# The last sum of a decoder step's expert outputs: two turned copies added in PSUM instead of one added row turned

### What does this kernel compute?

```python
act = jax.nn.silu(a) * b * combine[..., None].astype(hid.dtype)
return jnp.einsum('nef,efd->nd', act, w_eout)
...
x = x + g2[:, None, :] * hmoe(h2, w_router_grp, w_router_exp, w_expert_in, w_expert_out)
...
y = rms_norm(x, norm_final_g)
```

### What was edited?

The add on DVE goes, and with it the semaphore `s_ysum`. TensorE waits for the piece's loads themselves. For each chunk of 128 channels it now makes two plain matmuls with the identity as the moving operand in place of one transpose: the first half of `yR` with `start`, the second with `stop`, both into the same columns of the bank, so that PSUM accumulates the sum of the two turned halves. The signal `s_yt` is on the second.

```diff
-        s_ysum, s_yt = sem("out_rows_summed"), sem("out_rows_turned")
+        s_yt = sem("out_rows_turned")
...
             for t in range(4):
-                te.wait_ge(s_ysum, t + 1)
+                te.wait_ge(s_yl[t], 32)
                 for c in range(KD):
-                    m = te.transpose(banks[c][:, RT * t:RT * (t + 1)], yR[0:RT, t, 0, P * c:P * (c + 1)], ident[0:RT, 0:RT])
+                    for r in range(2):
+                        m = mm(banks[c][:, RT * t:RT * (t + 1)], yR[0:RT, t, r, P * c:P * (c + 1)], ident[0:RT, 0:RT],
+                               start=(r == 0), stop=(r == 1))
                     if t == 3:
                         m.then_inc(s_yt, 1)
...
-            for t in range(4):
-                ve.wait_ge(s_yl[t], 32)
-                ve.tensor_tensor(yR[0:RT, t, 0, :], yR[0:RT, t, 0, :], yR[0:RT, t, 1, :], ALU.add).then_inc(s_ysum, 1)
             for c in range(KD):
                 ve.wait_ge(s_yt, c + 1)
                 residual(c, banks[c], 40, s_x2)
```

### Where does the old version spend its time?

How to read it: one execution, slowest core, us unless ns; L and a number is a source line. 1 busy time by engine, 2 the same in 40 slices (tenths; PEclk the granted TensorE clock), 3 DMA queues, 4 the chain that set the end, 5 groups by cost and what they waited for, 6 DMA issues and landing times.

```text
span 908.8 us, 10592 instructions
## 1 busy us (share of the span) xinstructions
PE 748.5 (82%) x3868; PEld 404.8 (45%) x3868; DVE 264.8 (29%) x796; ACT 163.4 (18%) x401; POOL 81.5 (9%) x119
## 2 busy tenths in 40 slices
PE   2999999999999876877789995469978869688634
PEld 2636666555666552434357674333322323222212
DVE  0224323012000696655513214731110111101026
ACT  2012443111000562222210011101110101101002
POOL 0000000023000243000000000110110010110100
PEclk9999999999999899787979997659998999999766
DMA  9958667452450392799989704217999999998151
GB/s 360 399 199 314 237 247 286 173 229 93 160 211 0 135 375 99 256 393 350 353 359 424 316 0 185 58 33 301 425 423 424 421 424 422 425 420 334 61 118 58
DMA packets 51369, 238.57 MB, mean 263 GB/s; under 512 B 8930, under 2 KB 17122, under 8 KB 39090
## 3 DMA queue, kind: packets, MB, share of 16 engines
q1 hardware_dynamic: 42834, 223.93, 62.9%
q0 software_dynamic: 6176, 11.83, 3.8%
q10 hardware_dynamic: 2304, 2.10, 0.7%
HBM read 236.43 MB, written 18.09 MB: 280 GB/s over the span
## 4 chain that ended last, share of the span: by engine, by line
PE 67%; DMA 18%; DVE 9%; issue 3%; ACT 1%; SPq 1%; POOL 0%; POOLq 0%; DVEq 0%; ACTq 0%
PE bank L484 15%; DMA arena<-in_w_ein 15%; PE bank L845 8%; PE bank L457 6%; PE bank L778 4%; PE bank L787 4%; PE bank L865 4%; PE bank L440 2%; PE bank L527 2%; PE bank L738 2%; PE bank L681 2%; PE bank L492 2%; DMA arena<-in_w 1%; PE bank L704 1%; DMA arena<-y_rows 1%
## 5 line engine op out<-in xcount | busy, mean ns | idle before, releaser
L845 PE MATMUL bank<-arena 128*64 128x512 f32 x544 | 138.0, 666 | 33.3 <-DMA arena<-in_w_ein 31.4
L484 PE MATMUL bank<-arena 128*128 128x320 f32 x512 | 141.7, 433 | 0.0
L484 PEld LDWEIGHTS bank<-arena 128*128 128x128 f32 x512 | 95.7, 189 | 45.3 <-issue 6.4
L845 PEld LDWEIGHTS bank<-arena 128*64 128x64 f32 x544 | 42.1, 152 | 118.2 <-issue 84.4
L865 PE MATMUL bank<-arena 128*64 128x512 f32 x272 | 62.1, 598 | 1.4 <-issue 1.4
L1635 DVE COPY arena<-bank 128x512 f32<-128x512 f32 x17 | 11.8, 691 | 162.3 <-PE bank L834 162.3
L457 PE MATMUL bank<-arena 128*128 128x512 f32 x128 | 56.8, 594 | 0.0
L1099 ACT ACTIVATE arena<-bank 128x256 f32<-128x256 f32 x17 | 6.5, 385 | 180.1 <-PE bank L845 180.1
L1761 POOL DMA_INDIRECT y_rows<-arena,rows_of_slots_out x17 | 17.1, 1004 | 231.7 <-DVE arena L1649 231.7
L787 PE MATMUL bank<-arena 128*128 128x320 f32 x128 | 34.8, 432 | 1.5 <-DVE arena L1487 1.5
L457 PEld LDWEIGHTS bank<-arena 128*128 128x128 f32 x128 | 23.4, 187 | 28.5 <-issue 28.3
(11 more groups left out here) (313 smaller groups left out, 889.7 us busy)
## 6 DMA issues: line engine op xcount, KB each, us to landing
arena<-in_w_ein SPq DMA_DIRECT2D x16, 4096.0 KB, 34.2
arena<-in_w_eout SPq DMA_DIRECT2D x16, 2048.0 KB, 24.8
arena<-in_w_ada SPq DMA_DIRECT2D x12, 2048.0 KB, 8.8
arena<-in_w_in SPq DMA_DIRECT2D x10, 2048.0 KB, 10.0
arena<-in_k_pages SPq DMA_DIRECT2D x64, 320.0 KB, 6.5
arena<-in_v_pages SPq DMA_DIRECT2D x64, 320.0 KB, 10.0
arena<-in_cmp_pages SPq DMA_DIRECT2D x48, 128.0 KB, 9.3
arena<-in_win SPq DMA_DIRECT2D x16, 256.0 KB, 5.3
```

Source lines behind the costliest of these rows:

```text
L484: m = mm(banks[c % 4][:, 0:N], ring[q][:, k, P * (c % 4):P * (c % 4 + 1)], hT[:, k, :], start=(k == 0), stop=(k == KD - 1))
L845: m = mm(banks[2 + p % 2][CAP * e:CAP * (e + 1), :], xeT[p % 2][:, k, CAP * e:CAP * (e + 1)], wi2[p % 3][:, e, k, :], start=(k == 0), stop ...
```

### How fast was the old version?

| | us |
|---|---|
| median of 3 runs | 910.62 |
| lowest, highest | 907.68, 911.18 |
| the profiled execution, its own time | 910.62 |
| span of the profiled execution | 908.8 |
| TensorE busy | 748.5 (82%) |
| VectorE busy | 264.8 (29%) |
| ScalarE busy | 163.4 (18%) |

### Did it help?

Run time went up by 1.5%.

The changed kernel takes 922.93 us (median of 4, 920.47 to 924.48) against 909.15 us before (median of 4, 905.51 to 911.18): 13.8 us slower, a ratio of 1.0153 with a 95% interval of 1.0110 to 1.0197, that is 10.0 to 17.9 us. The forecast was 924.5 us in a range of 917 to 928. The profiled execution took 921.98 us, at a span of 920.2.

What follows compares the result with a forecast made beforehand. The tail was taken as bound by the `y_rows` loads, then a serial DVE-paced chain. With TensorE the new bound, its end moves from 899.17 to 913.1: 910.62 + 13.9 = 924.5 us, range 917 to 928.

Steps and rivals of the forecast that it cites:

- What goes: one add of four, 1.23 us: Tail: four DVE adds leave; three hide under waits for loads, only the fourth is on the chain, gaining 1.23 us.
- the rival "not slower": Tail products on TensorE cost one record each at 0.141 us, TensorE keeps up, gain 1.1 us, 909.5 us; chance 0.02.
- What comes: 128 records: L894: 32 transposes become 64 two-record matmuls, 128 records at 0.215 us, 27.5 us without a gap.
- The bounds 0.134 and 0.349: L894, us per record: 0.134 if weight load did not set the pace, 0.349 if load and stream did not overlap.
- The rival in which the columns moved set the pace: L894: columns, not weights, set the pace, 128 x 0.134 = 17.2 us; +3.6 us, 914.2 us; chance 0.02.
- The dear price: L894: by the skill's fourfold rule one matmul costs 0.56 us, 64 cost 36.1 us, kernel about 933 us.
- TensorE from idle to bound: Tail: 6.9 us of TensorE work a piece against 2.79 between landings; first residual at 900.75 instead of 890.05.
- The sums of squares no longer hidden: L900's 16 records wait behind all products, start at 906.55, end at 913.1; before, the end was 899.17.
- The clock: TensorE stays at 0.50, the 1.2 GHz level, over all of L894, argued from its 80 moved columns.
- the rival of a rising clock: Clock rises inside L894's stream: 914 us if by 885.5, 917.2 us if at 892; chance 0.12.
- The total: Whole kernel: +13.9 us, saved add included, on the profiled 910.62 us, giving 924.5 us.

Runs made afterwards that it cites:

- The kernel without the add: Changed kernel with only the old transposes of the first half, second expert's half left out; 18.7 us from first landing to add-and-scale, no whole time given.
- the accumulating transposes: Changed kernel with both products of each chunk in transpose mode, still summed in PSUM; 906.41 us, ratio 0.9978, timed anew 908.64 us, ratio 1.0002.
- the wide run: Changed kernel with 128 instead of 80 columns moved per matmul, still on 80 rows; 921.9 us, ratio 1.0158.
- the split run: Changed kernel with each product cut in two of 64 weight columns, 256 records; 909.74 us in one execution.
- the run with 64 plain products: Kernel before, DVE add kept, its 32 transposes made as plain matmuls with the identity, 64 records; 908.52 us, ratio 1.0003.

### Why was the prediction right, and where it was not?

- **What goes: one add of four, 1.23 us.** Right. The kernel without the add saved 1.2 us behind the last landing, the accumulating transposes 1.1 us, which is also what the rival "not slower" had worked out for one record per product.
- **What comes: 128 records.** Right by the count (x128), and the pace right: 0.213 measured between starts, 0.215 taken from L825. L894 took 27.4 us from its first record to L900's (876.97 to 904.36), forecast 27.5. The bounds 0.134 and 0.349 were both far off; the wide run shows that the pace is not the stream's, the split run that it is that of the load of one 128-column tile. The rival in which the columns moved set the pace took its 0.134 from L799, which moves 36 columns, so that price did not follow from its own condition.
- **The dear price** of 4 x 0.141 us per product would have given 933. Measured, a plain product took 2 x 0.213 = 0.43 us and one in transpose mode 0.133 to 0.137: 3.1 to 3.2 times. The Trainium skill's page TensorE: Matmul & The Clock Gate, section Terms, calls transpose mode four times faster for FP32; the measurement here is below that.
- **TensorE from idle to bound.** Right. The first residual came 21.7 us after the first landing (898.63 - 876.93), forecast 900.75 - 879.01 = 21.7.
- **The sums of squares no longer hidden.** Right in kind. The term was mis-sized by 0.5 us: L900 was over 33.6 us after the landing, forecast 34.1, since the clock rose 3.3 us after its start and not 4.2. In the run with 64 plain products it took 5.7 us: this term varies from execution to execution. That 12 of 16 records ran under the residuals before was read a little low: two more started at 897.38, before the last residual ended at 897.80. The sum does not use it.
- **The clock.** The value was right, 0.50 over all of L894, and the rival of a rising clock did not occur. The reason was not good enough. I argued by the columns moved (80 lies nearer to 36 and 42 than to 320), which says that a wider stream would have risen. The wide run did not. Nor did the one with 128 rows and 80 columns; only both together did. So the value on which most of the loss hangs (the stretch was 11.5 us shorter where the clock rose) was right in part by luck: the argument for it does not hold. L898 and L807, the two rows that rose, have 128 rows and 128 columns or more; L825 has 80 rows, L799 moves 36 columns. A reader of the earlier trace rows could have seen that L825, with the weights' shape of the new product, differs from those that rose in its rows too. The Trainium skill's page TensorE: Matmul & The Clock Gate, Part 1: The HAM clock gate, says that activity releases the throttle. This stream does not bear it out: 27.4 us without a gap at 0.50.
- **The total.** +13.9 us forecast from one profiled execution at 910.62; +13.8 us measured between medians, from a base of 909.15. The 1.6 us between 924.5 and 922.93 are nearly all in the base. That the two differences agree to 0.1 us is luck: the interval reaches from 10.0 to 17.9 us, and the chain itself grew by 13.4.

What stays open is which property of a stream decides on the clock; the runs show these forms of it and no more. Also not tried: the accumulating transposes with a finer order of the loads, which are their bound.

### What carries over to other kernels?

An engine that idles between arrivals can take on work for nothing only up to the arrival interval; work out the new time per piece first (here 6.9 us against 2.79), and then look at what stands behind it in the queue. In this fp32 kernel a plain matmul with an identity is two records, each with a weight load of its own (64 products, 128 of each), and a transpose is one (32 and 32): where two turned tiles are to be summed, accumulate transposes in PSUM. When so much of the sum hangs on a clock level, compare shapes in rows and in columns before saying which way it goes.

### What was not expected of the hardware?

- Transposes of 32-bit floats accumulate in PSUM: with them the kernel forms the sum of the two halves without DVE; 16 of them take 2.40 us at the lower clock.
- Two matmuls with 64 weight columns each run side by side: starts 0.007 us apart within a pair, the pairs 0.134 us apart, and 17.3 us for 256 records where 128 records of 128 columns took 27.6.
- More work was faster: 128 rows and 128 columns instead of 80 and 80 brought the clock to 1.00 after 3.0 us, and L894 from 27.6 to 16.0 us.
- A stream without any gap lost the clock: from 1.00 to 0.50 after 3.5 us, 32 records into it.
